# Paged sample attention: from a block of its own between two expert layers to stages between expert slots

### Which function is being tuned?

```python
def peer(h, w_q, sub_keys, u_tab, v_tab):        # 8 heads, 16 experts each, for every row
    q = (xf @ w_q).reshape(n, H_P, 2, D_HALF)
    s = jnp.einsum('nhcd,hckd->nhck', q, sub_keys)
    s_top, i_top = lax.top_k(s, TOPK)
    c_top, c_idx = lax.top_k(cand, TOPK)         # cand: the 16 x 16 sums of both halves
    gates = jax.nn.softmax(c_top, axis=-1)
    act = jax.nn.gelu(jnp.einsum('td,thkd->thk', xb, u_tab[ib]), approximate=False) * gb
    return jnp.einsum('thk,thkd->td', act, v_tab[ib])

def mla_attend(q_lat, q_pe, ckv, kpe, ckv_past, kpe_past):
    s = (jnp.einsum('bqhr,bkr->bhqk', ql, ckv)
         + jnp.einsum('bqhd,bkd->bhqk', qp, kpe)).astype(jnp.float32) * MLA_SCALE
    sp = (jnp.einsum('bqhr,bkr->bhqk', ql, ckv_past)
          + jnp.einsum('bqhd,bkd->bhqk', qp, kpe_past)).astype(jnp.float32) * MLA_SCALE
    p = jax.nn.softmax(jnp.concatenate([sp, s], axis=-1), axis=-1)
    return (jnp.einsum('bhqk,bkr->bqhr', p[..., :n_past], ckv_past)
            + jnp.einsum('bhqk,bkr->bqhr', p[..., n_past:], ckv))
```

### What was edited?

`latent_sample` is gone. The new `sample_round` cuts the same attention into stages, which run after the stages of the prompt's attention, one after every two slots: the queries and sequences 0 and 1 in layer 0, sequences 2 to 7 and the output projection in layer 1. A piece is 8 pages, gathered as rows only; TensorE turns them for the scores. A piece takes six stages, and a new piece begins every four; a running maximum per partition and group replaces the maximum over all scores, and the sum in SBUF is rescaled for each piece. The sum begins with the sequence's own row, read back from an output. The second copy of the cache is no longer read. In layer 1 the sample's x is complete only after head slot 27, so its norm comes at 28, its eight query projections (separate loads of the head weights) at 29 and 30, its routing at 31, and its 8 expert slots come last. The prompt's attention in layer 0 begins two head slots earlier, and more of its buffers share one arena.

```diff
 NQ_HEADS = 2 * H_P
-END_ORDER = (0, 1, 2, NT, 3)
+END_ORDER = (0, 1, 2, 3, NT)
...
-    SP = layer
-    SMP_AT = PAIR * SP + H_P
-    SMP_ROUTE = PAIR * SP + H_P - AHEAD
-    SMP_ROUTE_NO = SMP_ROUTE + AHEAD
+    SMP_AT = NW if last_layer else H_P
+    SMP_ROUTE = NW - 1 if last_layer else H_P - AHEAD
+    SMP_X, SMP_HEADS = NW - 4, NW - 3
+    ROUND_AT = PAIR - AHEAD
+    SMP_ROUTE_NO = SMP_AT
     SMP_SLOT = TOPK * SMP_AT
-    ENDS = (0, NT, 1, 2, 3) if layer == 0 else (0, 1, 2, NT, 3)
...
         dotted, gelud, gated_ready, diag_ready, rows_used, acc_used = (sem(n) for n in ("dotted", "gelud", "gated_ready", "diag_ready", "rows_used", "acc_used"))
         end_set, end_in, end_sq, end_root, end_inv, y_ready, y_out = (sem(n) for n in ("end_set", "end_in", "end_sq", "end_root", "end_inv", "y_ready", "y_out"))
...
 
         att = latent_round(nc, ctx, w, out, ident, x_sb, smp, layer, turn, eps, zeroed, acc_used)
+        smp_att = sample_round(nc, ctx, w, out, ident, x_sb, smp, layer, att)
+        assert att["stages"] <= GROUPS * (NW - ROUND_AT if layer == 0 else PAIR_NORM)
...
+        def smp_head(h):
+
+            if HEADS_IN <= h < H_P - 1:
+                at = (h - HEADS_IN) * (KC + 1) * D_KEY
+                return (att["arena"][:, at:at + KC * D_KEY].rearrange("p (k n) -> p k n", k=KC),
+                        att["arena"][:, at + KC * D_KEY:at + KC * D_KEY + D_KEY].rearrange("p (c n) -> p c n", c=2), smp_w_in, 32 * (H_P - 1 - HEADS_IN))
+            i = NQ_HEADS + (h if h < HEADS_IN else HEADS_IN)
+            return w_q[:, i % HEADS_IN], keys[:, i % HEADS_IN], w_q_in[i % HEADS_IN], 32 * (i // HEADS_IN + 1)
 
...
@@ -1083,11 +1102,11 @@
             return x_n[:, t % 3, :]
 
         def hooked(n):
-            return n >= PAIR if layer == 0 else n < PAIR_NORM
+            return n >= ROUND_AT if layer == 0 else n < SMP_X
 
...
+            steps = itertools.chain(att["sync"](sp), smp_att["sync"](sp))
 
...
                         load_head(i + HEADS_IN)
+                    if last_layer and n == SMP_X - 1 and g == 4:
+                        sp.wait_ge(s_ps, score_no(NW - 1) + 1)
+                        load_head(NQ_HEADS)
+                        load_head(NQ_HEADS + 1)
+                    if last_layer and n == SMP_X and g == 1:
+                        sp.wait_ge(smp_att["done"], 1)
+                        for h in range(HEADS_IN, H_P - 1):
+                            w_dst, k_dst = smp_head(h)[0:2]
+                            sp.dma_start(w_dst, w["w_q_heads"][layer, :, h]).then_inc(smp_w_in, 16)
+                            sp.dma_start(k_dst.rearrange("p c n -> p (c n)"), w["keysT"][layer][:, D_KEY * h:D_KEY * h + D_KEY]).then_inc(smp_w_in, 16)
+                    if last_layer and n == SMP_HEADS and g == 2:
+                        sp.wait_ge(smp_s_ps, 1)
+                        sp.dma_start(w_q[:, 0], w["w_q_heads"][layer, :, H_P - 1]).then_inc(w_q_in[0], 16)
+                        sp.dma_start(keys[:, 0].rearrange("p c n -> p (c n)"), w["keysT"][layer][:, D_KEY * (H_P - 1):D_KEY * H_P]).then_inc(w_q_in[0], 16)
                     if n >= 0 and hooked(n):
                         next(steps, None)
             for _ in steps:
...
+            def sample_gathers():
+                pool.wait_ge(smp_step, 6)
+                for k in range(H_P):
+                    gather(SMP_SLOT + k, smp_ids[:, k:k + 1])
+
+            steps = itertools.chain(range(att["stages"]), smp_att["pool"](pool))
...
                         pool.wait_ge(routed, 1)
                     gather(first_slot(n) + k, ids[:, n % (AHEAD + 1), k:k + 1])
+                    if hooked(n) and k % GROUP == GROUP - 1:
+                        next(steps, None)
+            if SMP_AT == NW:
+                sample_gathers()
 
...
+                    weigh(SMP_SLOT + GROUP * g, smp_gates[:, GROUP * g:GROUP * g + GROUP], own_row, DEC_BATCH)
+                    if last_layer and g == 1:
+                        end_square(3)
+                        end_roots(slice(3, 4), 4)
+
             square(0)
             roots(slice(0, 1), 1)
...
+                    if last_layer and n == SMP_X and g == 0:
+                        act.wait_ge(smp_att["done"], 1)
+                        square(NT)
+                        roots(slice(NT, NT + 1), NT + 1)
+                    if last_layer and n == SMP_X and g == 5:
+                        smp_xT_out()
+                    h = 4 * (n - SMP_HEADS) + g // 2
+                    if last_layer and 0 <= h < H_P and g % 2 == 0:
+                        smp_q_rows(h)
+                    if last_layer and 0 <= h < H_P and g % 2 == 1:
+                        smp_q_turned(h)
                     if g == 3 and n == PAIR_NORM:
                         xT_out(2)
                     if g == 4 and n == PAIR_NORM:
                         xT_out(3)
...
+            steps = itertools.chain(att["tensor"](pe), smp_att["tensor"](pe))
 
...
+            def smp_queries(h):
+
+                w_of, _, ready, count = smp_head(h)
+                pe.wait_ge(ready, count)
+                if h:
+                    pe.wait_ge(smp_q_out, h)
+                else:
+                    pe.wait_ge(smp_xT, 1)
+                    pe.wait_ge(zeroed, 4)
+                    pe.wait_ge(s_ready, score_no(NW - 1) + 1)
+                for k in range(KC):
+                    j = k % 4
+                    last = nc.tensor.matmul(q_banks[32 * j:32 * j + 32, 0, 0:D_KEY], xT[:, k, 256:288], w_of[:, k, :], start=(k < 4), stop=(k >= 4))
+                last.then_inc(smp_q_ps, 1)
+
+            def smp_turn_queries(h):
+                pe.wait_ge(smp_q_out, h + 1)
+                if h:
+                    pe.wait_ge(smp_qT, h)
+                else:
+                    pe.wait_ge(small_in, 96)
+                for c in range(2):
+                    last = nc.tensor.matmul(q_banks[:, 1, DEC_BATCH * c:DEC_BATCH * c + DEC_BATCH], q_smp[:, 128 * c:128 * c + 128], own_row32[:], start=True, stop=True)
+                last.then_inc(smp_qT_ps, 1)
+
...
+            def sample_slots():
+                for g in range(H_P // GROUP):
+                    experts(SMP_SLOT + GROUP * g, ENDS.index(NT), g == 0, g == H_P // GROUP - 1)
+
...
+                        smp_turn_queries(h)
+                    if last_layer and 0 < h <= H_P and g % 2 == 0:
+                        smp_scores(NQ_HEADS + h - 1)
+                    if (n, g) == SPREAD_PE[0]:
                         smp_spread_x(0)
-                    if n == SMP_ROUTE - 1 and g == 6:
+                    if (n, g) == SPREAD_PE[1]:
                         smp_spread_x(1)
                     if hooked(n):
                         next(steps, None)
+            if SMP_AT == NW:
+                sample_slots()
             for _ in steps:
                 pass
 
 
-PAST_BUFS, PAST_PIECE, PAST_PIECES = 3, 8, NP // 8
-TURNED_BUFS = 3
+PAST_PIECE, PAST_PIECES = 8, NP // 8
 ROW = PAST_PIECE * (R_KV + D_ROPE)
 
 
...
-def latent_sample(nc, w, ident, x_sb, smp):
...
+
+def sample_round(nc, ctx, w, out, ident, x_sb, smp, rnd, att):
+
+    B, SLOTS, PAGES = DEC_BATCH, PAST_PIECE, 3
     M = 2 * H_C
-    KEYS = NQ * 128
...
+    ROUND_SEQS = ((0, 1), (2, 3, 4, 5, 6, 7))[rnd]
+    SETUP = 13 if rnd == 0 else 8
+    NPC = PAST_PIECES * len(ROUND_SEQS)
+    LAST_AT = SETUP + 4 * (NPC - 1)
+    OUT_AT = LAST_AT + 11
+    STAGES = LAST_AT + 10 if rnd == 0 else OUT_AT + 7
...
+    def group(j):
+        return slice(M * j, M * j + M)
+
+    def piece_at(s, offset):
+
+        p, rest = divmod(s - SETUP - offset, 4)
+        return p if rest == 0 and 0 <= p < NPC else None
+
+    def merge_stage(i, step):
+
+        last = PAST_PIECES * i + PAST_PIECES - 1
+        return SETUP + 4 * last + 6 + step * (4 if last + 1 < NPC else 1)
+
+    def merge_at(s, step):
+        for i in range(len(ROUND_SEQS)):
+            if merge_stage(i, step) == s:
+                return i
+        return None
+
...
+                    sp.dma_start(w_qx, w["w_qx"].rearrange("(k p) n -> p k n", p=128)).then_inc(wqx_in, 16)
+                    sp.dma_start(w_ukT, w["w_ukT"]).then_inc(uk_in, 16)
+            for i in range(len(ROUND_SEQS)):
+                if s == SETUP + 16 * i - 4:
+                    first_sum(i)
+            if rnd == 1 and s == LAST_AT + 4:
+                sp.wait_ge(s_ps, NPC)
+                sp.dma_start(w_uv, w["c_w_uv"][0].rearrange("(k p) h n -> p k (h n)", p=128)).then_inc(uv_in, 16)
+            if rnd == 1 and s == LAST_AT + 6:
+                sp.wait_ge(o_ps, NPC)
+                sp.dma_start(w_outs[0], w["c_w_out"][0].rearrange("(k p) n -> p k n", p=128)[:, 0:4, :]).then_inc(wout_in[0], 16)
+            if rnd == 1 and s == OUT_AT:
+                sp.wait_ge(oT_ps, 1)
+                sp.dma_start(w_outs[1], w["c_w_out"][0].rearrange("(k p) n -> p k n", p=128)[:, 4:8, :]).then_inc(wout_in[1], 16)
+            yield
...
+        def gather_past(p):
+
```

(260 more changed lines are left out.)

844 lines of the change are left out of this document (338 added, 506 removed).

### What did one profiled run look like?

One profiled execution on the slowest core, in us unless ns is written; L12 is line 12 of the kernel. 1 busy time (PEld: TensorE's weight loads), 2 busy tenths in 40 slices (PEclk: granted clock), 3 DMA queues, 4 the chain that ended last, 5 costly groups with the idle time before them and its releaser, 6 DMA issues. The chain is left out here.

```text
span 3409.9 us, 42704 instructions
## 1 busy us (share of the span) xinstructions
PE 2511.0 (74%) x14591; PEld 1064.3 (31%) x14591; DVE 2165.2 (63%) x5255; ACT 1432.6 (42%) x4186; POOL 1278.5 (37%) x1178
## 2 busy tenths in 40 slices
PE   8988677666668877766658767888867777766665
PEld 7645222111123343322125543443333222211110
DVE  4873566766767667766523256678757666676665
ACT  3121344443445456643312234467635444443444
POOL 0111333444444445433425324434424444444442
PEclk9978777776688999977669878899978777867666
DMA  4023899999999999999988689999999999999998
GB/s 167 4 79 147 355 418 419 419 417 419 419 412 395 407 412 411 415 398 365 419 356 336 239 327 417 410 412 412 416 372 373 419 418 418 419 413 417 419 419 341
DMA packets 223654, 1249.16 MB, mean 366 GB/s; under 512 B 28143, under 2 KB 70287, under 8 KB 81605
## 3 DMA queue, kind: packets, MB, share of 16 engines
q0 software_dynamic: 157440, 1137.78, 81.3%
q1 hardware_dynamic: 64701, 107.76, 8.7%
q10 hardware_dynamic: 1296, 0.90, 0.1%
HBM read 1242.36 MB, written 4.46 MB: 366 GB/s over the span
## 5 line engine op out<-in xcount | busy, mean ns | idle before, releaser
L1674 PE MATMUL p_acc<-p_rows,p_diag 64*64 64x512 f32 x8192 | 1396.1, 786 | 701.1 <-ACT p_diag L1243 691.2
L1141 POOL DMA_INDIRECT p_rows<-in_peer_uv,p_ids x1024 | 1135.3, 1109 | 1663.1 <-PE p_acc L1674 1501.8
L1490 DVE CUSTOM_DVE_ANT_0 p_rows<-p_rows,p_x_n 128x1024 f32<-128x1024 f32 x1024 | 1241.6, 1224 | 739.7 <-DMA p_rows<-in_peer_uv,p_ids 738.9
L1674 PEld LDWEIGHTS p_acc<-p_rows,p_diag 64*64 64x64 f32 x8192 | 278.5, 158 | 1659.3 <-ACT p_diag L1243 1511.7
L1237 ACT ACTIVATE p_acts<-p_dots 128x1 f32<-128x1 f32 x1040 | 210.0, 202 | 1347.9 <-DVE p_dots L1490 1341.4
L1243 ACT ACTIVATE p_diag<-p_unit,p_gated 128x64 f32<-128x64 f32 x1024 | 356.0, 348 | 33.6
L1239 ACT ACTIVATE p_gated<-p_acts,p_gates 128x1 f32<-128x1 f32 x1024 | 301.6, 295 | 33.2
L1637 PE MATMUL p_q_banks<-p_xT,p_w_q 128*128 128x256 f32 (+3 forms) x1152 | 250.3, 380 | 25.0 <-DMA p_keys<-in_keysT 16.6
L1637 PEld LDWEIGHTS p_q_banks<-p_xT,p_w_q 128*128 128x128 f32 x1152 | 212.6, 206 | 73.7 <-issue 44.9
L1237 ACT ACT_TABLE_LOAD x100 | 128.3, 1283 | 5.1 <-DVE p_dots L1490 3.4
L541 DVE SCALAR_TENSOR_TENSOR a_conv<-a_u,a_conv_wc,a_conv 128x512 f32<-128x512 f32 x120 | 86.7, 794 | 0.0
(11 more groups left out here) (415 smaller groups left out, 2622.0 us busy)
## 6 DMA issues: line engine op xcount, KB each, us to landing
p_w_q<-in_w_q_heads SPq DMA_DIRECT2D x32, 1024.0 KB, 9.7
p_rows<-in_peer_uv,p_ids POOLq DMA_INDIRECT x1024, 15.6
d_turned_c<-in_cache_turned SPq DMA_DIRECT2D x64, 144.0 KB
r_arena<-in_c_w_out SPq DMA_DIRECT2D x8, 1024.0 KB, 26.1
a_w_in<-in_ab_w_in SPq DMA_DIRECT2D x6, 1024.0 KB, 11.6
r_arena<-in_w_qx SPq DMA_DIRECT2D x16, 384.0 KB, 13.3
r_arena<-in_c_w_in SPq DMA_DIRECT2D x2, 2688.0 KB, 13.6
a_w_in<-in_ab_w_out SPq DMA_DIRECT2D x1, 4096.0 KB, 13.8
```

Source lines behind the costliest of these rows:

```text
L1141: nc.gpsimd.indirect_dma_start(out=rows[:, slot % RING, :], out_offset=None, in_=w[f"peer_uv{layer}"], in_offset=bass.IndirectOffsetOnAxis ...
L1490: nc.vector.tensor_tensor_reduce(rows[:, k % RING, 0:D_MODEL], rows[:, k % RING, 0:D_MODEL], x, 1.0, 0.0, ALU.mult, ALU.add, dots[:, slot ...
L1674: last = nc.tensor.matmul(acc[64 * c:64 * c + 64, 512 * r:512 * r + 512], diag[of, slot // GROUP % 4, j, :], rows[of, (slot + j) % RING, a ...
```

### How long did it take before?

| | |
|---|---|
| median of 3 runs | 3409.24 us (3400.9 to 3414.19) |
| profiled execution | 3411.71 us, span 3409.9 us |
| busy TensorE, VectorE, ScalarE, GpSimd | 74%, 63%, 42%, 37% |
| moved by DMA | 1249.16 MB, mean 366 GB/s |
| last sum of layer 0's experts ends | about 1742 us |
| `latent_sample` | about 1742 to 1954 us |

### What was predicted before the run?

The prediction took transfers to bound the kernel almost everywhere, with queues full at 419 GB/s in expert slots. 3410 - 212 + 137 = 3335 us, plus losses of 17 and 8 us, gave 3360 us, range 3330 to 3398.

### Did it help?

The kernel now needs 5.8% more time.

The change made the kernel slower: 3603.41 us (median of 9 runs, 3593.43 to 3621.62) against 3408.78 us for the kernel before, ratio 1.058, 95% interval 1.0559 to 1.060. The profiled execution has a span of 3605.0 us and a granted clock of 0.819. The sample's attention is `sample_round` in the code. A group is two expert slots, and a stage is the part of an attention that each engine runs after a group.

What follows compares the result with a forecast made beforehand.

Steps and rivals of the forecast that it cites:

- The stretch between the layers goes: Between the two expert layers: the sample attention standing alone for 212 us, at 314 GB/s on average, is taken away, -212 us.
- 57.5 MB join queues that are full: Under the expert slots: page gathers, weights, new head loads and first sums move in full queues at 419 GB/s, +137 us.
- the sum 3286 us: Counterpart of the forecast's sum before losses, which was 3410 - 212 + 137 = 3335 us with plain slots at 419 GB/s.
- Losses of 25 us: Sample stages over about 170 groups, 850 us: 2% slower transfers, 17 us; two or three short stalls, 8 us more.
- The ring of eight buffers: In the expert slots: eight slots hide most of the table-switch delay, as TensorE, the busiest, works 66% of plain slots.
- The strongest way to the other side: In-order engines: waiting stages hold experts; two table switches for each of 32 pieces, 83 us unhidden, give 3443 us; slower 0.08.
- The end is about as long as before: At the kernel's end: no change in length, since the sample's routing is done halfway through the last slot.

### Why was the prediction wrong?

The main cause: in the sample's new attention TensorE writes PSUM and VectorE and ScalarE read it in the same stage, the part that each engine runs after every group of two expert slots. This ties the three engines to one loop and costs 312 us. With VectorE's and ScalarE's steps one group later, and no other edit, the kernel took 3291.6 us instead of 3603.4, and was then 3.35% faster than the one before. The forecast was 3360 us, 1.4% faster. Without the loop the change is the gain that was forecast, and more.

- *The stretch between the layers goes, -212 us.* Right. Layer 0's last sum ends, and layer 1's first norm begins, 7 us apart in the new trace; before, 212 us of attention stood between.
- *57.5 MB join queues that are full, +137 us.* Right in bytes: 1249.2 MB before, 1240.7 after, and 8.5 MB less is what the terms give, 18.9 MB of turned pages out and 10.4 MB of head loads and first sums in. (A head load with its keys is 1.18 MB and not 1.15; the 9.4 MB for eight are right.) These two terms make a sum of 3335 us before losses. The rate in plain slots was 426 GB/s and not 419. If that held for every byte it would be 1240.7 / 0.419 - 1240.7 / 0.426 = 49 us to the good, and the sum 3286 us; the kernel with the later readers measured 3292. But 49 us is an upper bound, since in that kernel layer 0's stretch beside the prompt's attention ran at 411 GB/s and the last 300 us at 420 and less. That the two agree within 6 us is in part luck.
- *Losses of 25 us, 17 of them 2% of the 850 us of sample stages, as beside the prompt's attention.* This is the step that failed. The loss was 268 us against the sum of 3335 us, and 312 us against the same kernel without the loop. The rate was carried over from the prompt's attention, 410 GB/s, to the sample's, which ran at 300, though they differ in the one thing that counts. In the prompt's, VectorE's maximum comes one stage after TensorE's scores (`head_at(s, 1)` and `head_at(s, 0)` in the code); in the sample's both stand in one stage (`piece_at(s, 3)`), and so do each part of the page turns and its copy out of PSUM (offsets 0, 1 and 2). The code of the two attentions shows this without a run.
- *The ring of eight buffers that the gathers fill hides most of a stage's wait, since TensorE works only 66% of plain slots.* Wrong in kind. The ring lets the gathers run ahead, and they had: from 2520 to 3270 us VectorE's dots never waited for one, while GpSimd stood idle for 540 us until TensorE freed a buffer. What was missing was a lead of the engines on each other. VectorE's next dot stands behind a reader of TensorE's stage, that stage behind this group's experts, and those behind this group's dots. Every group pays the whole loop: 8 to 10 us for two slots whose gathers take 4.9. TensorE was busy 65% and in the rest waited almost only for ScalarE's gates; a low busy share was no reserve.
- *The strongest way to the other side: waiting stages hold the experts behind them, +83 us by two table switches for a piece.* The way was right, the price was not. Without the sample's table switches the kernel took 3543.8 us, 60 us less. The other 252 us go with the hand-offs, for which this term had no price.
- *The end is about as long as before.* Right: in the last stretch of about 100 us the DMA engines are busy 87% in the kernel before, 90% in the changed one and 87% with the later readers.

Where the 312 us lie, by the two traces: layer 0's last sum starts at 1840.7 us instead of 1758.3, 82 us; from there to the last piece's maximum, 3286.2 instead of 2975.1 us, another 229. By pieces of 8 pages: 9.8 us more for each of 23 intervals in layer 1 and 9.5 for each of 7 in layer 0 make 293. Some of it is TensorE's clock, which was lower in the loop (0.79) than without it (0.87): the expert matmuls of a piece, taken by busy time, are 12.2 us in the one and 9.5 in the other.

Too much work for the slots is ruled out, since the same work ran at 426 GB/s once the readers came later. Turning only half of the pages on TensorE gave 9 us, no more than the runs differ by: for each piece the turns took 1.0 us less and the expert matmuls 0.5 us more, 927 ns each instead of 889, at a lower granted clock.

The Trainium skill, "Perfetto Trace Analysis", section "Optimization Strategy", says that a kernel with several regimes may gain by interleaving them, and that one should look for what blocks the gaps of the engine that matters. The runs here agree with both: interleaving gave 3.35%, but only after what blocked the gaps, a reader ahead of the next dot, was moved.

### What carries over to other kernels?

When a second pipeline is threaded through a first one on engines that run in order, list for each hand-off the place of writer and reader in the order of *both* pipelines. If the reader of step s stands ahead of the first pipeline's work s + 1, and the writer behind its work s, the engines are locked to each other, whatever their busy shares, and rows that have landed ahead in a ring do not help; let the readers run one step later. In a trace this looks like a chain that goes round the engines with no transfer in it, beside a reader that waits long for its writer (here 304 us of 680, and 26 with the later readers). Price such a change by the loop of hand-offs of one group against the time that its transfers take, not by bytes and busy time alone.

### What did the runs show of the hardware?

- A saving on TensorE was in part lost to slower matmuls: with 8 of 16 page turns gone the granted clock from 2520 to 3200 us was 0.76 instead of 0.78 and a 64x512 matmul took 927 instead of 889 ns, 0.5 us for each piece against 1.0 us saved. With the loop undone and TensorE busier (75% instead of 65%) the clock was 0.87 instead of 0.79 in the sample's stretch of layer 1.
- A switch between Gelu and Exp held ScalarE for its load, 1283 ns: the load starts 0.01 us after the activation before it (2962.89 + 0.46, then 2963.36) and the next activation 0.02 us after its end (2963.36 + 1.28, then 2964.66). The Trainium skill, "ScalarE: Activation LUTs", section "What ACT_TABLE_LOAD costs", has the same 1283 ns and another 1380 ns of drain for each switch. The trace does not agree on the second: no such gap stands on either side of these loads, and with 80 of them taken out, 103 us by their own time, the kernel was 60 us faster.
- Gathers of 8 KB rows by the same code ran at 418 to 419 GB/s in plain slots of the kernel before, in both of its traces, and at 424 to 427 in those of the changed kernel and its variants. One chip showed both rates, and an unread 18.9 MB input did not change them; what does stays open.
